# The first block's trailing means on VectorE instead of GpSimd

### What does this kernel compute?

```python
h = rmsnorm(x, norm1_g[l]) * (1.0 + scale1) + shift1
proj = h @ w_in[l] + b_in[l]
p = proj[..., :POOL_WIDTH]
a = proj[..., POOL_WIDTH:POOL_WIDTH + 2 * CONV_WIDTH]
g = proj[..., POOL_WIDTH + 2 * CONV_WIDTH:]
y_pool = pool_branch(p, pool_w[l], pool_scale[l], pool_up[l])
y_conv = conformer_branch(a, dw_kernel[l], dw_bias[l], ...)
merged = jax.nn.sigmoid(g[..., :D_MODEL]) * y_pool + jax.nn.sigmoid(g[..., D_MODEL:]) * y_conv

def causal_window_mean(xg, w):
    s = xg.shape[1]
    xf = xg.astype(jnp.float32)
    cs = jnp.cumsum(xf, axis=1)
    shifted = jnp.pad(cs, ((0, 0), (w, 0), (0, 0)))[:, :s]
    count = jnp.minimum(jnp.arange(1, s + 1), w).astype(jnp.float32)[None, :, None]
    return ((cs - shifted) / count).astype(xg.dtype)

# in pool_branch
pooled = jnp.concatenate(
    [causal_window_mean(p[..., i * POOL_GROUP_WIDTH:(i + 1) * POOL_GROUP_WIDTH], w)
     for i, w in enumerate(POOL_WINDOWS)], axis=-1)
mixed = (pooled - p).reshape(b, s, POOL_GROUPS, POOL_GROUP_WIDTH)

# in conformer_branch
glu = a[..., :CONV_WIDTH] * jax.nn.sigmoid(a[..., CONV_WIDTH:])
y = lax.conv_general_dilated(glu, dw_kernel[:, None, :], ...)   # depthwise, 31 taps
```

### Which lines change?

GpSimd's loop over the four windows is taken out. VectorE makes each mean after the first of the two `ahead` calls of convolution pair `c`, so ahead of that pair's gated product. The correction of the first 16 positions is applied to the window sum, and the division by `w` and the subtraction of `p` are one instruction.

```diff
+        n_window = [0]
+
+        def window_mean(c):
+
+            v.wait_ge(sm["pads"], 2)
+            v.wait_ge(sm["p_out"], c + 1)
+            if c:
+                v.wait_ge(sm["mixed"], c)
+            w, src, shift, lv, lo_col = POOL_WINDOWS[c], p_pad[:, c, :], 1, 0, 0
+            while shift < w:
+                lo_col += shift
+                dst = pooled[:, lv % 2, :]
+                v.wait_ge(sm["window"], n_window[0])
+                ve.tensor_tensor(dst[:, lo_col:], src[:, lo_col:], src[:, lo_col - shift:PAD_POOL + S - shift], ALU.add).then_inc(sm["window"], 1)
+                n_window[0] += 1
+                src, shift, lv = dst, shift * 2, lv + 1
+            v.wait_ge(sm["const_in"], 80)
+            v.wait_ge(sm["window"], n_window[0])
+            ve.tensor_tensor(src[:, PAD_POOL:2 * PAD_POOL], src[:, PAD_POOL:2 * PAD_POOL], window_fix[:, c, :], ALU.mult).then_inc(sm["window"], 1)
+            n_window[0] += 1
+            v.wait_ge(sm["window"], n_window[0])
+            ve.scalar_tensor_tensor(mixed[:, c, :], src[:, PAD_POOL:], 1.0 / w, p_pad[:, c, PAD_POOL:], ALU.mult, ALU.subtract).then_inc(
+                sm["mixed"], 1)
+
         tap_work = taps()
         for c in range(CT):
             ahead(slab_of["in", c])
         for c in range(CT):
             for half in range(2):
                 ahead(slab_of["in", 4 + 2 * c + half])
+                if not half:
+                    window_mean(c)
                 if half:
                     v.wait_ge(sm["sig_out"], c + 1)
                     ve.tensor_tensor(glu[:, c, PAD_CONV:], a_val[:], tmp[:, c % 2, :], ALU.mult).then_inc(sm["glu"], 1)
...
-        n_window = 0
-        po.wait_ge(sm["pads"], 2)
-        for c, w in enumerate(POOL_WINDOWS):
-            po.wait_ge(sm["p_out"], c + 1)
...
-            while shift < w:
...
-                ge.tensor_tensor(dst[:, lo_col:], src[:, lo_col:], src[:, lo_col - shift:PAD_POOL + S - shift], ALU.add).then_inc(sm["window"], 1)
...
-            ge.tensor_scalar(body, src[:, PAD_POOL:], 1.0 / w, None, ALU.mult).then_inc(sm["window"], 1)
...
-            ge.tensor_tensor(body[:, 0:PAD_POOL], body[:, 0:PAD_POOL], window_fix[:, c, :], ALU.mult).then_inc(sm["window"], 1)
...
-            ge.tensor_tensor(body, body, p_pad[:, c, PAD_POOL:], ALU.subtract).then_inc(sm["mixed"], 1)
```

More of the change, by code:

```diff
@@ L1586, in pool_program @@
         ge.memset(glu[:, :, 0:PAD_CONV], 0.0).then_inc(sm["pads"], 1)
-        n_window = 0
-        po.wait_ge(sm["pads"], 2)
-        for c, w in enumerate(POOL_WINDOWS):
-            po.wait_ge(sm["p_out"], c + 1)
-            src, shift, lv, lo_col = p_pad[:, c, :], 1, 0, 0
-            while shift < w:
-                lo_col += shift
-                dst = pooled[:, lv % 2, :]
-                po.wait_ge(sm["window"], n_window)
-                ge.tensor_tensor(dst[:, lo_col:], src[:, lo_col:], src[:, lo_col - shift:PAD_POOL + S - shift], ALU.add).then_inc(sm["window"], 1)
[L1599 to L1602, removed]
-            ge.tensor_scalar(body, src[:, PAD_POOL:], 1.0 / w, None, ALU.mult).then_inc(sm["window"], 1)
-            po.wait_ge(sm["const_in"], 80)
-            po.wait_ge(sm["window"], n_window + 1)
-            ge.tensor_tensor(body[:, 0:PAD_POOL], body[:, 0:PAD_POOL], window_fix[:, c, :], ALU.mult).then_inc(sm["window"], 1)
-            n_window += 2
-            po.wait_ge(sm["window"], n_window)
-            ge.tensor_tensor(body, body, p_pad[:, c, PAD_POOL:], ALU.subtract).then_inc(sm["mixed"], 1)
         for n in range(KT):
```

### What does the profiler show before the change?

How to read it: one execution, slowest core, us unless ns; L and a number is a source line. 1 busy time by engine, 2 the same in 40 slices (tenths; PEclk the granted TensorE clock), 3 DMA queues, 4 the chain that set the end, 5 groups by cost and what they waited for, 6 DMA issues and landing times.

```text
span 2753.5 us, 31780 instructions
## 1 busy us (share of the span) xinstructions
PE 2567.6 (93%) x12199; PEld 2156.4 (78%) x12199; DVE 1861.8 (68%) x3383; ACT 978.4 (36%) x1324; POOL 603.9 (22%) x418
## 2 busy tenths in 40 slices
PE   3996989989999999999999997999979978999997
PEld 2884779989998888888888885888857644788886
DVE  6797579878995888888888877444234646544433
ACT  2322233225774333333333334323224533423321
POOL 2400235443001545455533202000010001100000
PEclk9998999999999999999999998999989988999999
DMA  6443434666667999999999971322222210222321
GB/s 245 161 155 97 130 95 142 148 170 213 231 228 247 333 347 340 342 346 339 365 382 362 373 245 54 104 96 94 98 90 96 85 42 16 94 97 94 99 98 46
DMA packets 190375, 505.33 MB, mean 184 GB/s; under 512 B 16465, under 2 KB 83793, under 8 KB 188561
## 3 DMA queue, kind: packets, MB, share of 16 engines
q1 hardware_dynamic: 127296, 304.85, 33.2%
q0 software_dynamic: 38144, 138.43, 13.5%
q10 hardware_dynamic: 24784, 60.03, 6.9%
HBM read 457.37 MB, written 45.88 MB: 183 GB/s over the span
## 4 chain that ended last, share of the span: by engine, by line
PE 82%; DVE 9%; ACT 2%; issue 2%; ACTq 2%; POOL 1%; DMA 1%; DVEq 0%; SPq 0%; POOLq 0%
PE bank L335 25%; PE bank L337 25%; PE bank L336 25%; PE bank L495 3%; DVE conv L1151 3%; ACTq L801 1%; PE bank L592 1%; DVE w_lo L1077 1%; DVE ada_acc L1065 1%; PE bank L616 1%; POOL sq_sum L1581 1%; ACT w_hi L673 1%; PE bank L432 1%; PE bank L600 1%; DMA x<-x_dram 0%
## 5 line engine op out<-in xcount | busy, mean ns | idle before, releaser
L335 PE MATMUL bank<-h_hi,w_hi 128*128 128x512 f32 (+1 forms) x2336 | 879.2, 376 | 50.2 <-DVE h_lo L1119 14.8
L337 PE MATMUL bank<-h_hi,w_lo 128*128 128x512 f32 (+1 forms) x2336 | 860.7, 368 | 0.0
L336 PE MATMUL bank<-h_lo,w_hi 128*128 128x512 f32 (+1 forms) x2336 | 860.1, 368 | 0.0
L1077 DVE TENSOR_TENSOR w_lo<-raw,w_hi 128x1024 fp32r<-128x1024 f32 x423 | 524.7, 1243 | 479.6 <-ACT w_hi L673 475.8
L673 ACT CAST w_hi<-raw 128x1024 fp32r<-128x1024 f32 x480 | 502.4, 1049 | 669.1 <-PE bank L337 571.9
L335 PEld LDWEIGHTS bank<-h_hi,w_hi 128*128 128x128 f32 x2336 | 443.5, 190 | 116.3 <-issue 40.5
L336 PEld LDWEIGHTS bank<-h_lo,w_hi 128*128 128x128 f32 x2336 | 443.6, 190 | 54.6 <-issue 2.0
L337 PEld LDWEIGHTS bank<-h_hi,w_lo 128*128 128x128 f32 x2336 | 442.4, 189 | 53.6
L335 PE MATMUL bank<-w_hi,act_hi 128*128 128x512 f32 x768 | 304.5, 397 | 6.8 <-DVE act_lo L1347 6.2
L337 PE MATMUL bank<-w_hi,act_lo 128*128 128x512 f32 x768 | 299.9, 391 | 0.0
L336 PE MATMUL bank<-w_lo,act_hi 128*128 128x512 f32 x768 | 299.8, 390 | 0.0
(11 more groups left out here) (225 smaller groups left out, 2762.4 us busy)
## 6 DMA issues: line engine op xcount, KB each, us to landing
raw<-expert_u_dram SPq DMA_DIRECT2D x128, 512.0 KB, 5.5
raw<-expert_v_dram SPq DMA_DIRECT2D x128, 512.0 KB, 7.3
raw<-ffn_gate_up_dram SPq DMA_DIRECT2D x88, 512.0 KB, 3.3
raw<-w_in_dram SPq DMA_DIRECT2D x52, 512.0 KB, 4.2
raw<-ada_w_dram SPq DMA_DIRECT2D x48, 512.0 KB, 4.5
g_scratch<-stage ACTq DMA_DIRECT2D x12, 2048.0 KB, 7.7
g_tile<-g_scratch SPq DMA_DIRECT2D x32, 768.0 KB, 11.7
raw<-ffn_down_dram SPq DMA_DIRECT2D x44, 512.0 KB, 3.3
```

The source lines that it names most:

```text
L335: te.matmul(out, a_hi, b_hi, start=start, stop=False)
L336: te.matmul(out, a_hi, b_lo, start=False, stop=False)
L337: te.matmul(out, a_lo, b_hi, start=False, stop=stop).then_inc(sm["blocks"], 1)
L1077: ve.tensor_tensor(w_lo[:, k % SPLIT_SLOTS, :], raw[:, i % RAW_SLOTS, :], w_hi[:, k % SPLIT_SLOTS, :].bitcast(F32), ALU.subtract).then_inc ...
```

### How fast was the old version?

| | |
|---|---|
| time before, median of 3 | 2759.66 us (2754.93 to 2761.45) |
| profiled execution's own time | 2755.43 us |
| its span | 2753.5 us |
| PE busy | 2567.6 us (93%) |
| DVE busy | 1861.8 us (68%) |
| ACT busy | 978.4 us (36%) |
| POOL busy | 603.9 us (22%) |
| mean granted TensorE clock | 0.976 |

### What happened to the run time?

The edit hardly moved the run time (+0.33%).

| | before | changed |
|---|---|---|
| median | 2760.55 us (6 runs) | 2768.27 us (6 runs, 2766.18 to 2771.17) |
| profiled execution, span | 2755.43 us, 2753.5 us | 2766.18 us, 2764.3 us |
| ratio | | 1.0033, 95% interval 1.0021 to 1.0044 |

The changed kernel is slower by 0.33%, about 9 us by this ratio; the two medians lie 7.7 us apart. Measured a second time, with 11 runs of it beside 21 of the kernel before, the ratio is 1.0022 (1.0013 to 1.0031), about 6 us (6.9 us between the medians).

A forecast was written before the change was run, and what follows sets the result against it. VectorE's taps were taken to bound the input stage, so only VectorE work after its last idle time counts: 0.8 us (third mean) + 3.6 us (fourth) = +4.4 us, giving 2764 us, range 2758 to 2769.

The forecast's parts named there:

- no change beyond 0.2%: Whole program: the measured time stays within 0.2% of the kernel before; likeliest outcome, chance 0.61.
- VectorE's last idle time of the input stage: Ahead of the third gated product, 2.16 us idle; only VectorE work placed after it was said to lengthen the program.
- The sum of the stage: Input stage up to the conv sum: 0.8 us of the third mean plus 3.6 us of the fourth, +4.4 us.
- the first two means cost nothing: VectorE, input stage: first mean (1.6 us) paid by the relief, second (2.3 us) filling 3.36 us of idle.
- GpSimd's relief saves nothing: Input stage: VectorE's rest beside GpSimd speeds up from 2.08 to 1.23 us, but that only widens a 3.36 us idle.
- The forecast's way to a clearly slower kernel: Chained VectorE instructions stall 0.3 us instead of 0.09, later-fed weights cost a little: +7 us, 2767 us; slower had chance 0.33.
- TensorE waits longer, but hidden: Input stage: TensorE waits longer and its later projections are fed later, both hidden by the taps; no size given.
- what follows shifts by as much: Behind the conv sum: the rest of the program moves later by the same +4.4 us.
- the 0.09 us assumed: VectorE's added means: each chained instruction pays about 0.09 us more, 1.29 against 1.20 us.

### Why was the prediction right in its mechanism and wrong in its outcome?

The forecast was 2764 us, +0.16%, with "no change beyond 0.2%" as the likeliest outcome; 2768.27 us and +0.33% were measured, and +0.22% (0.13 to 0.31%) when it was measured again.

**The main cause of the slower kernel** is VectorE work behind VectorE's last idle time of the input stage, as the prediction had it. From ScalarE's first write of a `p` tile to the second half of the conv sum, which waits for the last taps, the kernel before takes 162.2 us and the changed one 166.7 us, +4.45 us in both of its profiles. With the same means moved into VectorE's idle times the stretch is 162.1 us and the ratio 1.0007 (0.9998 to 1.0016), 4.3 us less than the changed kernel on the same chip; with all four behind the last idle time it is 173.4 us and the ratio 1.0037.

**The sum of the stage was right.** It was forecast as 0.8 us of the third mean and 3.6 us of the fourth, together +4.4 us. Measured were 3.03 us for the third mean, which made the third gated product 0.69 us later once the idle ahead of it was used up, and 3.75 us for the fourth, together 4.44 us.

**That the first two means cost nothing was right.** The first took 1.63 us, and 1.91 us of idle still stand ahead of the first gated product. Behind the second, 1.98 us of idle are left of 3.36. **That GpSimd's relief saves nothing was right too:** the rest that took 2.08 us beside GpSimd takes 1.23 us now, and an idle time behind it took that up. The forecast's example of a rest "without" GpSimd, 1.23 us at 98.52 us, was not quite one, as GpSimd's instruction from 97.52 to 99.01 us ran beside it.

**The forecast's way to a clearly slower kernel** was +7 us by 0.3 us of stall at each chained instruction. Its number came near the measured one, but not its mechanism: a chained window add paid about 0.12 us.

**That TensorE waits longer, but hidden, was right, though not at the place one looks first.** Its wait for the taps is 11.9 us as before. Its waits for rests grew from 0.5 to 3.0 us, since its gates are fed later by the same chain; the taps end later by as much as the last gate does, so these waits are no cost of their own.

**The step that failed is "what follows shifts by as much",** the assumption that the program behind the input stage keeps its length. The stage's 4.45 us are 0.16% of the time, just inside the 0.2% that was given the highest chance. Behind the stage the changed program lost 2.0 to 2.3 us more in the attention, near 2316 us of the span, in every profile with means on VectorE (two of the changed kernel, three of its variants) and in none of the three with means on GpSimd. There VectorE comes 0.2 to 0.4 us later to a pass over 128x512, GpSimd's subtraction has begun 0.03 to 0.20 us ahead of it, and the pass takes 1.62 to 1.78 us in place of 0.68; what hangs on it is later by 2 us. Together, 4.45 + 2.2 = 6.7 us or 0.24%, which lies in both measured intervals (1.0021 to 1.0044, and 1.0013 to 1.0031 when measured again); the stage's 0.16% alone lies in the second and not in the first. The 2.2 us rest on the profiles. The medians don't show them by themselves: the 0.07% that the kernel with the means in idle times keeps isn't distinguishable from zero, and the kernel with all means behind the last idle time, which should lose 11.2 + 2.2 = 13.4 us, lost 10.6 us between the medians, with an interval of 1.0023 to 1.0050 that reaches from 6 to 14 us.

The Trainium skill, "SBUF — State Buffer", section "Who interferes with whom", says that VectorE instructions with two inputs in SBUF and GpSimd instructions that read SBUF share a port pair, and that whichever issues first has it for the whole instruction while the other is blocked. By that rule, a start 0.2 us earlier or later decides who pays. The traces agree: VectorE's pass takes 0.68 us when it is first, and 1.62 us when it is second by 0.19 us, which is 0.54 us beyond the end of GpSimd's 1.27 us.

**What stays open:** what holds VectorE back by 0.2 to 0.4 us there. Counted with waits, the delay lies ahead of the same record of VectorE's stream, the 3520th, in all five profiles that lost, and an instruction-queue packet moves with it, so a pause at a fixed place of the stream is the likely cause; it was not tested. Eighteen tiny VectorE instructions added to the kernel before did not bring the loss about, but the change adds 22 records, so this does not rule the stream's length out. Giving GpSimd's stream its old length with 22 memsets did not take the loss away. What the first measurement shows beyond 6.7 us (9 us by the ratio, 7.7 us between the medians) is open as well. Both profiles of the changed kernel have the steps of 1.4 to 1.6 us near 900 and 1400 us, where TensorE's granted clock was lower, but the second profile of the kernel before has lost as much elsewhere and takes as long behind the stage (2529.1 against 2529.6 and 2529.4 us), and two profiles of that same kernel differ by 4.7 us there.

### What carries over to other kernels?

For work that is added to an engine with a fixed order, find that engine's last idle time ahead of the instruction that ends the stage: work placed in front of it is paid by idle as far as that reaches, work behind it is paid in full. Here the same 18 instructions cost the stage 0, 4.5 or 11.2 us by their place alone, even where TensorE starved for 6.59 us meanwhile. A forecast of a few microseconds in 2760 must leave room for ties between VectorE and GpSimd far behind the change, and for the times at which the clock rises and falls, which move as much; so time a stage between two of its own instructions, and not by the span or by the wait that seems to bound it.

### What did the runs show of the hardware?

- An unchanged kernel varies by stretches of half clock. Its two profiles show the rise of TensorE's clock at 57.9 and 60.3 us, after the same 8 us of idle, and spans of 2753.5 and 2759.3 us.
- A tie of 0.2 us between VectorE and GpSimd is worth about 2 us: VectorE's pass took 0.68 us when first and 1.62 us when second (1.78 us when second by only 0.03 us), GpSimd's two subtractions 3.04 us when second and 1.27 and 1.37 us when first.
- A chained window add takes 0.74 us of VectorE (124.30 - 122.09 = 2.21 us from the first of three to the next instruction). A gated product of nearly the same width, on which the next instruction does not wait, takes 0.60 us (115.64 to 116.24 us). So the chain costs some 0.12 us an instruction (estimate, after allowing for the 13 elements more), a little more than the 0.09 us assumed.
- VectorE stood still for 0.2 to 0.4 us ahead of the same record of its stream, the 3520th with waits counted, in the five profiles in which no long instruction ran while it came up. That the record's place is the cause is not shown.
